# Side transfers, norm inputs, the last residual and the second channel mixer's weights in a macaron decoder layer

**Profile.** The page is one execution under the profiler, slowest core; times in us unless marked ns, Lnnn a source line. Parts: engine busy times, 40 slices in busy tenths (PEclk is TensorE's granted clock), DMA queues, the critical chain, the costliest instruction groups (busy, mean ns, idle before and its releaser), DMA issues.

```text
span 1781.9 us, 24307 instructions; the slowest of 8 cores (1749.2 to 1781.9 us)
## 1 busy us (share of the span) xinstructions
PE 1642.9 (92%) x7812; PEld 754.3 (42%) x7812; DVE 870.2 (49%) x1464; ACT 729.6 (41%) x1165; POOL 124.9 (7%) x240
## 2 busy tenths in 40 slices
PE   5979896997999989999699999899999869999996
PEld 1435342443544435444254444344444324444442
DVE  4272424335675467644675444544654434533335
ACT  4303021114795247762278842477872211311113
POOL 0201110110000000000000000000000001100000
PEclk9989998999999999999899999999999989999999
DMA  7798977759645584545976456945467889854442
GB/s 188 92 125 126 130 135 134 102 86 214 196 100 124 185 246 116 103 97 181 283 186 168 79 122 189 259 110 94 90 153 205 202 182 151 182 93 72 78 71 95
DMA packets 86921, 255.92 MB, mean 144 GB/s; under 512 B 10304, under 2 KB 12624, under 8 KB 86352
## 3 DMA queue, kind: packets, MB, share of 16 engines
q0 software_dynamic: 30848, 107.49, 39.3%
q1 hardware_dynamic: 55952, 146.88, 26.2%
HBM read 333.76 MB, written 44.56 MB: 212 GB/s over the span
## 4 chain that ended last, share of the span: by engine, by line
PE 80%; DMA 12%; DVE 3%; ACT 2%; issue 2%; SPq 1%; POOL 0%; DVEq 0%; ACTq 0%; POOLq 0%
PE ps_all L558 80%; DMA ring<-wb 3%; DMA spill<-ma 2%; DMA ma<-x 2%; DMA ring<-f1d 1%; DMA ma<-posr 1%; DMA ring<-f1g 1%; DMA ma<-spill 1%; ACT mb L584 1%; DVE hS L596 1%; DMA hS<-x 1%; ACT ma L584 1%; SPq L205 1%; DVE mb L591 0%; DVE ma L596 0%
## 5 line engine op out<-in xcount | busy, mean ns | idle before, releaser
L558 PE MATMUL ps_all<-ntm,ring 128*128 128x512 bf16 x2224 | 543.9, 388 | 38.3 <-DVE hS L596 17.7
L558 PE MATMUL ps_all<-B,ring 128*128 128x512 bf16 x2112 | 475.7, 382 | 15.7 <-DVE B L596 10.4
L558 PEld LDWEIGHTS ps_all<-ntm,ring 128*128 128x128 bf16 x2224 | 219.6, 100 | 312.0 <-issue 75.0
L558 PE MATMUL ps_all<-aF,ring 128*128 128x512 bf16 x1232 | 300.8, 386 | 31.3 <-DVE aF L591 24.8
L558 PEld LDWEIGHTS ps_all<-B,ring 128*128 128x128 bf16 x2112 | 206.7, 98 | 263.4 <-issue 24.4
L584 ACT ACTIVATE fa<-ps_all 128x512 f32<-128x512 f32 x176 | 105.0, 597 | 494.2 <-PE ps_all L558 493.7
L591 DVE TENSOR_TENSOR aF<-fa,ps_all 128x512 bf16<-128x512 f32 x154 | 105.6, 687 | 256.3 <-PE ps_all L558 225.6
L596 DVE SCALAR_TENSOR_TENSOR hS<-ps_all,hS 128x512 f32<-128x512 f32 x232 | 157.1, 689 | 91.1 <-PE ps_all L558 90.1
L558 PEld LDWEIGHTS ps_all<-aF,ring 128*128 128x128 bf16 x1232 | 121.3, 99 | 180.4 <-issue 48.8
L584 ACT ACTIVATE mb<-ps_all 128x512 bf16<-128x512 f32 (+1 forms) x304 | 162.2, 577 | 49.0 <-PE ps_all L558 47.4
L584 ACT ACT_TABLE_LOAD x89 | 114.2, 1283 | 77.4 <-PE ps_all L558 69.1
(11 more groups left out here) (117 smaller groups left out, 1176.8 us busy)
## 6 DMA issues: line engine op xcount, KB each, us to landing
ring<-wb SPq DMA_DIRECT2D x112, 512.0 KB, 4.4
ring<-f2g POOLq DMA_DIRECT2D x66, 512.0 KB, 5.8
ring<-f1g POOLq DMA_DIRECT2D x44, 512.0 KB, 8.2
ma<-spill SPq DMA_DIRECT2D x80, 256.0 KB, 6.4
wb<-wm POOLq DMA_DIRECT2D x28, 512.0 KB, 14.1
ring<-wb SPq DMA_DIRECT2D x48, 256.0 KB, 3.9
spill<-ma SPq DMA_DIRECT2D x32, 256.0 KB, 6.7
hS<-spill SPq DMA_DIRECT2D x16, 512.0 KB, 7.8
```

The costliest lines, as they stand in the source:

```text
L558: i = e.matmul(_ap(o), lhsT=_ap(l), rhs=_ap(r), start=st, stop=sp)
```

**Old kernel.**

| | before |
|---|---|
| time, median of 3 runs | 1782.39 us (1774.5 to 1782.5) |
| profiled execution: its own time, its span | 1782.96 us, 1781.9 us |
| TensorE (PE) busy | 1642.9 us, 92% |
| VectorE (DVE), ScalarE (ACT) busy | 870.2 us, 729.6 us |
| GpSimd's DMA queue (q0), hardware queues (q1) | 107.49 MB, 39.3%; 146.88 MB, 26.2% |
| 0 to 130 us: PE busy; clock; DMA share | 96.8 us; 0.94, then 0.86 from 60 us; 0.68, then 0.89 |
| 130 to 300 us: PE busy; clock; DMA share | 147.2 of 170 us; 0.94; 0.90 |
| 1406.6 to 1449.8 us (last seam): PE busy; clock; DMA share | 24.1 of 43.2 us; 0.83; 0.95 |

**Computes.**

```python
def _swiglu(x, wg, wu, wd):
    return (jax.nn.silu(x @ wg) * (x @ wu)) @ wd        # width 2816
...
def _mixer(h, mem, positions, ...):
    u = _rmsnorm(h, mix_norm)
    z = u @ w_in  # single combined input projection (B,S,D_IN)
    cq, ckv, krope, gq, gk, gv, ga, gr, xq, gz = _split_cols(z, IN_WIDTHS)
    o_mla = _mla(...) @ mla_w_o      # causal attention with rotary positions
    o_gla = _gla(...) @ gla_w_o      # chunked gated linear attention
    o_x = _cross(...) @ x_w_o        # attention into 256 memory tokens
    gates = jax.nn.sigmoid(gz.reshape(B, S, N_BRANCH, D) + gate_bias)
    merged = gates[:, :, 0] * o_mla + gates[:, :, 1] * o_gla + gates[:, :, 2] * o_x
    return merged @ w_out
...
        h = h + 0.5 * _swiglu(_rmsnorm(h, ffn1_norm[l]), ffn1_wg[l], ffn1_wu[l], ffn1_wd[l])
        h = h + _mixer(h, mem, positions, ...)
        h = h + 0.5 * _swiglu(_rmsnorm(h, ffn2_norm[l]), ffn2_wg[l], ffn2_wu[l], ffn2_wd[l])
    return _rmsnorm(h, final_norm)
```

**Modification.** Each transfer is planned to land 0.8 us later than before, and some carry a further slack of 4 or 12 us (positions, memory, x of tile 3, residuals). The slack is in the plan alone. The rewriting of mixer weights starts two blocks later. Tile 3's mixer input is normed on chip after its first channel mixer, and kept in half of residual slot 1 until mixer tile 3 has used it; tile 2's is normed during mixer tile 1. The second channel mixer of tiles 0 and 1 uses slot 0 alone, one after the other. Tile 3's residual stays in slot 1 after its mixer, and is normed from there. The second channel mixer's weights, brought in as bf16 for tile 0, are stored to DRAM as bf16, and later tiles read that copy.

```diff
...
                 t.r = []
         return op
 
-    def dma(self, q, out, in_, outs=(), ins=(), waits=(), nbytes=0, after=None):
+    def dma(self, q, out, in_, outs=(), ins=(), waits=(), nbytes=0, after=None, slack=0.0):
         op = self.add([(q, lambda e: e.dma_start(out=_ap(out), in_=_ap(in_)), 0.9 if q == "pool" else 0.06)],
                       outs=[out, *outs], ins=[in_, *ins], waits=waits)
         if after is not None:
...
         op.dma = True
         op.hw = q != "pool"
         op.nbytes = nbytes
+        op.slack = slack
         return op
 
     def schedule(self, places, limits):
...
             if op.dma:
                 begin = max(start + cost + 0.6, dma_free)
                 dma_free = begin + op.nbytes / 270e3
-                end = dma_free + (1.6 if op.hw else 2.6)
+                end = dma_free + (2.4 if op.hw else 3.4) + op.slack
             else:
                 end = start + cost + (0.25 if e == "pe" else 0.15)
             op.end = end
...
     out_d = nc.dram_tensor("outT", [NT, 128, 8 * TT], F32, kind="ExternalOutput").ap()
     wb_d = nc.dram_tensor("wb", [NMB, 128, 2048], BF16).ap()
     sp_d = nc.dram_tensor("spill", [NT, 128, 8 * TT], F32).ap()
+    f2bg_d = nc.dram_tensor("f2bg", [ND, 128, 2048], BF16).ap()
+    f2bd_d = nc.dram_tensor("f2bd", [4, 128, 256 * ND], BF16).ap()
     rs_d = nc.dram_tensor("rstd", [NT, 128, TT], F32).ap()
 
     f = FW(nc)
...
     def rope_tables(t):
         p_, a_, k_, m_ = M2.get(), M2.get(), M2.get(), M2.get()
         q = slice(64, 128)
-        f.dma("sp", p_.i32()[q, :], pos_d[:, t * TT:(t + 1) * TT], nbytes=131072, after=f.last_pe)
+        f.dma("sp", p_.i32()[q, :], pos_d[:, t * TT:(t + 1) * TT], nbytes=131072, after=f.last_pe, slack=12.0)
         a, kf, m = a_[q, :], k_[q, :], m_[q, :]
         cp(a, p_.i32()[q, :], eng="dve")
         ts(a, a, vecs[q, V_IF:V_IF + 1], vecs[q, V_PH:V_PH + 1], ALU.mult, ALU.add)
...
 
         for c in range(8):
             b = wide.get()
-            f.dma("sp", b, src(c), nbytes=262144, after=after)
+            f.dma("sp", b, src(c), nbytes=262144, after=after, slack=4.0 if after is None else 12.0)
             deal(c, b)
             wide.put(b)
 
...
             for q in range(4):
                 wds.append(wload(dn_d[q][:, base * 256:(base + ns) * 256], ns, 256 * ns, "rf" if kind == "f" else "rw"))
                 if keep is not None:
-                    f.dma("sp", keep[1][q][s], R(wds[q].t, None)[:, 0:ns * 256], nbytes=65536 * ns)
+                    f.dma("sp", keep[1][q][:, base * 256:(base + ns) * 256], R(wds[q].t, None)[:, 0:ns * 256], nbytes=65536 * ns)
             order = [(q, c2, i) for q in range(4) for c2 in range(2) for i in range(n)]
             if last and by_tile:
                 order.sort(key=lambda x: x[2])
...
     def memory_kv():
         memf = [M2.get() for _ in range(4)]
         for i in range(4):
-            f.dma("sp", memf[i], mem_d[i], nbytes=262144, after=f.last_pe)
+            f.dma("sp", memf[i], mem_d[i], nbytes=262144, after=f.last_pe, slack=12.0)
         src = [memf[c // 2][:, (c % 2) * 256:(c % 2 + 1) * 256] for c in range(8)]
         mt = [M1.get() for _ in range(4)]
         dst = [mt[c // 2][:, (c % 2) * 256:(c % 2 + 1) * 256] for c in range(8)]
...
     SC = 1.0 / math.sqrt(96.0)
     SCX = 1.0 / math.sqrt(128.0)
 
-    def mixer_tile(t, nM, between, before_out, out_norm):
+    def mixer_tile(t, nM, between, before_out, out_norm, res=None):
         f.mark(f"proj{t}")
         kvq = [M2.get() for _ in range(5)]
         w = [mload("cq", i, 8) for i in range(3)]
...
             for c2 in range(2):
                 c = cg * 2 + c2
                 py = proj(w_, c2 * 128, 128, mT, bank("m"))
-                hc = M2.get()
-                f.dma("sp", hc, spT[t][c], nbytes=262144)
+                hc = res[c] if res else M2.get()
+                f.dma("sp", hc, spT[t][c], nbytes=262144, slack=4.0)
                 stt(hc, py, 0.5, hc, ALU.mult, ALU.add)
-                f.dma("sp", spT[t][c], hc, nbytes=262144)
                 sums.take(hc)
-                M2.put(hc)
+                if not res:
+                    f.dma("sp", spT[t][c], hc, nbytes=262144, slack=4.0)
+                    M2.put(hc)
         M1.put(*mT)
         out_norm(sums.rstd("m"))
 
...
         f.dma("sp", rsT[t], r, nbytes=262144)
         wide.put(r)
 
+    nM = {0: NTB[2], 1: NTB[0], 2: NTB[2],
+          3: [T(hS[:, 1, 4 + c // 2, (c % 2) * 256:(c % 2 + 1) * 256].bitcast(BF16), f"nl{c}") for c in range(8)]}
+    n2 = {0: NTB[1], 1: NTB[0], 2: nB[0], 3: nB[1]}
+
     def norm_from_dram(t, vec, outs, r=None):
         if r is None:
             r = M2.get()
-            f.dma("sp", r, rsT[t], nbytes=262144)
+            f.dma("sp", r, rsT[t], nbytes=262144, slack=4.0)
         stream(lambda c: spT[t][c], lambda c, b: scaled(outs[c], b, vec, c, r), M2)
         M2.put(r)
 
...
         M2.put(r)
 
     mem_steps = memory_kv()
+
+    todo = list(range(NMB))
 
     def side1(j):
         if j == 1:
...
             next(mem_steps, None)
         if j == 12:
             x3_norm()
-        if j >= 1:
-            for i in (2 * j - 2, 2 * j - 1):
-                convert(i)
+        for _ in range(3 if 14 <= j < 18 else 2 if j >= 3 else 0):
+            convert(todo.pop(0))
 
     def quiet(*a):
         return None
...
     sums = [Squares(M2, M1, "f") for _ in range(3)]
     ffn(f1_d, [nB[0], nB[1], nB[2]], (0, 1, 2), "f", True, lambda i, c: sums[i].take(hslot[i][c]), side1, by_tile=True,
         opening=OPENING)
-    nM = {0: NTB[2], 1: NTB[0], 2: NTB[0], 3: NTB[0]}
-    n2 = {0: NTB[1], 1: NTB[2], 2: nB[0], 3: nB[1]}
     take_over(NTB[2], aT[2])
     r = sums[0].rstd("f")
     for c in range(8):
...
     f.base = LATER
     sums_b = Squares(F2, F1)
     ffn(f1_d, [nB[3]], (0,), "w", False, lambda i, c: sums_b.take(hslot[0][c]), lambda j: load_x(3, 0) if j == 0 else None, WIDE)
+    take_over(nM[3], hslot[1][4:8])
+    r = sums_b.rstd("w")
+    for c in range(8):
+        scaled(nM[3][c], hslot[0][c], V_MIX, c, r)
+    F2.put(r)
+    spill(3, 0)
     f.base = 0
-    keep_rstd(3, sums_b.rstd("w"), F2)
-    spill(3, 0)
 
     mixer_tile(0, nM[0], quiet, quiet, lambda r: norm_from_dram(0, V_F2, n2[0], r))
     rope_tables(2)
-    mixer_tile(1, nM[1], quiet, lambda: norm_from_dram(2, V_MIX, nM[2]), lambda r: norm_from_dram(1, V_F2, n2[1], r))
+    mixer_tile(1, nM[1], lambda: norm_from_dram(2, V_MIX, nM[2]), quiet, lambda r: norm_from_dram(1, V_F2, n2[1], r))
     rope_tables(3)
 
     f.mark("ffn2a")
...
             outputs.add(op.seq)
         sums.wide.put(r)
 
+    f2_b = ([T(f2bg_d[i], f"f2bg{i}") for i in range(ND)], [T(f2bd_d[q], f"f2bd{q}") for q in range(4)])
     for t in (0, 1):
         f.base = (2 + t) * LATER
         sums_f = Squares(F2, F1)
-        ffn(f2_d, [n2[t]], (t,), "w", False, lambda i, c: sums_f.take(hslot[t][c]),
-            lambda j: reload(t, t) if j == 0 else None, WIDE)
-        final(t, t, sums_f, "w")
+        ffn(f2_b if t else f2_d, [n2[t]], (0,), "w", False, lambda i, c: sums_f.take(hslot[0][c]),
+            lambda j: reload(t, 0) if j == 0 else None, WIDE, keep=None if t else f2_b)
+        final(0, t, sums_f, "w")
     f.base = 0
 
-    mixer_tile(2, nM[2], quiet, lambda: norm_from_dram(3, V_MIX, nM[3]), lambda r: keep_rstd(2, r, M2))
-    mixer_tile(3, nM[3], lambda: norm_from_dram(2, V_F2, n2[2]), quiet, lambda r: norm_from_dram(3, V_F2, n2[3], r))
+    def last_norm(r):
+        for c in range(8):
+            scaled(n2[3][c], hslot[1][c], V_F2, c, r)
+        M2.put(r)
+
+    mixer_tile(2, nM[2], quiet, quiet, lambda r: keep_rstd(2, r, M2))
+    mixer_tile(3, nM[3], lambda: norm_from_dram(2, V_F2, n2[2]), lambda: take_over(hslot[1][4:8], nM[3]), last_norm, hslot[1])
     epoch[0] = 3
     f.mark("ffn2b")
     f.base = 4 * LATER
     sums_l = [Squares(M2, M1, "f") for _ in range(2)]
-    ffn(f2_d, [n2[2], n2[3]], (0, 1), "f", True, lambda i, c: sums_l[i].take(hslot[i][c]),
-        lambda j: [reload(2 + i, i) for i in range(2)] if j == 0 else None, by_tile=True)
+    ffn(f2_b, [n2[2], n2[3]], (0, 1), "f", True, lambda i, c: sums_l[i].take(hslot[i][c]),
+        lambda j: reload(2, 0) if j == 0 else None, by_tile=True)
     for i in range(2):
         final(i, 2 + i, sums_l[i], "f")
     f.mark("end")
```

More of the change, by code:

```diff
@@ L94 @@
     __slots__ = ("seq", "alts", "deps", "raw", "dma", "table", "eng", "start", "end", "ev", "snap", "nbytes", "hw",
-                 "pri", "banks", "opens")
+                 "pri", "banks", "opens", "slack")
     def __init__(self, seq, alts, deps, raw):
@@ L108, in __init__ @@
         self.opens = []
+        self.slack = 0.0
 PATIENCE = 6.0
```

**Effect.** New time over old: 0.9723, so faster.

The changed kernel takes 1730.93 us (median of 4 runs, 1729.17 to 1733.15) against 1782.24 us for the kernel before beside it. The ratio is 0.9723, with a 95% interval of 0.9694 to 0.9751: 51 us less. The forecast was 1744 us, with 1718 to 1775 as its range. Some executions of any of these kernels run slower because the cores of one die get a lower clock; all ratios leave them out.

A forecast was written before the change was run, and what follows sets the result against it. TensorE, busy for 92% of the span, was taken to bound the kernel, so only its stops could be won back: 46 us gained less 8 us charged, net 38 us, giving 1744 us, range 1718 to 1775.

The forecast's parts named there:

- Last seam: Near 1407 us: keeping the last residual on chip removes its store and reload, winning 15 of 18.7 us.
- Early stops: Positions load early, tile 3's x loads near 273 us: later planning wins 10 of 13.9 and 10 of 17.7 us.
- Mixer weights: TensorE's waits for mixer weights, 17.5 us in all, shorten by 6 through earlier norms and later planning.
- Clock: Fewer stops mean fewer stretches at a lower granted clock (0.83 around the last seam): 5 us gained.
- Cost of the stores of the copy: Stores of 22 gate and up blocks and their down blocks hold ring buffers, precede mixer loads in SyncE's order: 8 us lost.
- The way to the other side: SyncE's waits before block stores delay mixer loads, 22 times about 2.5 us: 55 us lost, ending near 1792; slower 0.08.

**Why the prediction was right.**

The main cause is the last seam, where the last mixer tile ends and the last channel mixer begins, with 24 of the 43 us that the median core gained. Before, that tile's residual was stored to DRAM and read back for the norm while f32 weights were being loaded; the stores took 23.2 us to land, and TensorE idled for 5.97 and 12.75 us. With the residual sent to DRAM again and the bf16 copy of the weights taken away, the kernel slowed by 20 us and idled 14.71 us at the seam in one stop. With either of the two left in place the seam stayed closed, or nearly: the residual alone undone cost about 5 us, with 3 us of idle time, the copy alone nothing. The change cured one stop twice. A part of the gain needs the plan as well: with only the transfers planned to land as before, the seam idled 6 us and took 103 us instead of 95.

Point by point, the forecast's terms against the median core:

- Last seam: 15 us forecast, 24 measured. The path was right, store, reload, norm. The term was too small because all 19 us of idle time went, and because the matmuls of this stretch took 95 us instead of 97 to 101 us (the eight cores before, without idle time); on the slowest core the granted clock around the stop rose from 0.83 to 1.00. That the forecast took the residual alone for the cure was too simple: the halved traffic of the copy closes the seam too, but for 3 us of idle time.
- Early stops: 20 us forecast, 10 for the stop behind the positions load and 10 for that behind tile 3's x loads, put down to the plan (transfers planned to land later) alone; 14 measured (11 in the opening, 3 behind it). This is the step that failed in its reasons. Most of the gain at the positions load came from the later rewriting of the mixer weights: with its old start alone put back, the load took 25.1 us to land instead of 7.4, the opening was back at 158 us, and since VectorE waited only 5.4 us for the load under the new plan (18.5 before), TensorE stopped for a weight load instead, for 11.1 us. With the old plan and the late rewriting the opening stayed at 148 us; 3 to 5 us of the stop came back on seven of the eight cores. The x loads were priced by the 17.7 us of the slowest core, but on the other seven cores TensorE's longest wait there was 0.4 to 6.9 us, and the slowest core of the kernel after still stops for 15.3 us. In this stretch the plan gave 12 us (250 us without it and 238 with it; with the early rewriting 241 before and 229), and the later rewriting took 9 of them back: 34 of its 42 transfers now fall there, where 29 did. Over both stretches together (398 us before, 384 after) the plan without the late rewriting gives 11 us (387), the late rewriting without the plan nothing (398).
- Mixer weights: 6 us forecast from shorter waits. The waits grew instead, from 17.5 to 24.9 us on the slowest cores of the profiled executions (median of the eight cores: 19.6 to 23.8 us). The token mixers' stretch gained 8 us all the same, but only 2 of idle time; the rest is busy time. What gave it isn't shown: with any one part undone, or two, that stretch stayed at 958 to 963 us, where it took 969 before.
- Clock: 5 us forecast over all; TensorE's busy time for the same matmuls fell by 13.7 us on the slowest cores, whose mean granted clock rose from 0.967 to 0.981. These us lie within the stretches above.
- Cost of the stores of the copy: 8 us charged, none found beyond the noise, since the kernel without the copy ran at a ratio of 0.9724 against 0.9723. The way to the other side was that SyncE, waiting for each weight load before it can store the block, would delay mixer loads by 22 times 2.5 us, or 55 us; no row gave the 2.5 us. Such waits came, and were longer, but the kernel without them ran no faster. SyncE's waits in the kernel after (us in total, times, longest us), which neither the kernel before nor the one without the copy has:

```profile
SPq L387 <- DMA ring<-f2g: 71.5, 12, 10.8
SPq L387 <- DMA ring<-f2d: 41.0, 8, 7.5
```

That the sum came out near was partly luck. On the median core a seam and a clock term that were too small, and a charge that wasn't due, outweighed early terms that were too large; another 8 us came from the slowest core moving nearer to the median, which the forecast didn't have. The forecast read its stops from the slowest core. Between the slowest core before and the slowest after, the five stretches shrank by 15.7, 10.6, 1.8, 23.5 and 0.7 us: on these the early stops gave 26 us, and the token mixers almost nothing.

Undone on their own, the plan costs 22 us, the rewriting 5, the residual 5 and the copy nothing; the two 5s aren't clear of the noise. Such costs don't add up to the 51 us, because the parts overlap: of the seam's 24 us, the old plan alone loses 8, and the residual sent to DRAM without the copy loses all. The plan's 22 is measured in the presence of the late rewriting that it pays for, so it isn't what it would gain on the kernel before. The moved norms and the slot that tiles 0 and 1 now share weren't undone alone, nor were the plan's longer latency and its slack told apart.

**What to carry to other kernels.**

A stop behind a DRAM round trip has two lengths: how long the transfers take under the load of that moment, and how much other work the order puts in front of the reader. Undo parts in pairs before calling one of them useless: here the bf16 copy cost nothing to leave out until the residual went back to DRAM, and then both together cost 20 us. When transfers are moved out of one crowded stretch, price the stretch that they move to: with the late rewriting and the old plan, the 9 us gained in the opening were all lost in the stretch behind it, until the plan allowed for later landings. And before pricing a stop by the slowest core, see whether the other cores have it: here 17.7 us on one core stood beside 0.4 to 6.9 us on the others.

**What the runs showed of the hardware.**

Loads that turn f32 into bf16 on the way took twice the DMA time for the same bytes landed. At the seam 5.12 MB of them used 60.2% of the 16 engines for 50 us, 0.170 MB for each us of all engines; loads of the bf16 copy brought 6.07 MB in 35.7% of as long, 0.340 MB for each us. The kernel before, with f32 loads there, had 4.19 MB in 49.9%, 0.168 MB.

A transfer's time to land followed the traffic of other engines' queues. At the seam, the last residual's store and reload on the chain took 27.2 us beside bf16 weight loads issued by GpSimd and 45.3 us beside f32 ones. Which half of the trip suffers differed: beside f32 loads the stores landed in 23.2 us and the reloads in 8.2 us at the median in the kernel before, and in 12.9 and 23.3 us with residual and copy both undone. A positions load of 128 KB landed in 7.4 us while GpSimd's queue took 74.1% of the DMA engines (60 to 130 us), and in 25.1 us while it took 89.6%. The Trainium skill, in "DMA: Bandwidth & Descriptors", section "Issuing engines are not separate DMA queues", states that transfers of all issuing engines run on the same 16 DMA engines and interleave. The numbers just given agree with that.
